# Gathering an expert's token rows whole and copying them to the quarter layout on ScalarE

### What does this kernel compute?

```python
def moe_ffn(x, w_router, b_router, w_e1, b_e1, w_e2, b_e2):
    xt = x.reshape(T, D)                                  # T = 512, D = 1024
    logits = xt @ w_router + b_router
    top_val, top_idx = lax.top_k(logits, TOP_K)           # TOP_K = 4 of 32 experts
    gate = jax.nn.softmax(top_val, axis=-1)
    # for each expert e, over the tokens xb that chose it:
    hb = xb @ w_e1[e] + b_e1[e]                           # 1024 -> 2048
    y = clamped_swiglu(hb) @ w_e2[e] + b_e2[e]            # 1024 -> 1024
    # each token sums gate * y over its 4 experts
h = layer_norm(DEEPNORM_ALPHA * h + ffn, ln2_g, ln2_b)
```

### What was edited?

The gather takes whole rows of 4 KB: one indirect DMA for an expert, into a new tile `rows_in`, whose partition 32 b + t holds token t of block b. ScalarE then copies the 16 pieces of 32 partitions by 256 columns into the quarter layout (`xq`), and VectorE's transpose waits for these copies. The gather for the next expert waits until the copies have read `rows_in`. The index table has one column for an expert in place of four, made by one more small matmul. `rows_in` takes 4 KB of each partition, and the scratch for the descriptors of dynamic DMAs goes from 8192 to 4096 bytes. One semaphore is merged into another in the mixers' part.

```diff
+        rows_in = sb("rows_in", D)
...
         XTAB_AT = 2
-        SLOTS_AT = XTAB_AT + NB * N_ITER
+        SLOTS_AT = XTAB_AT + N_ITER
...
+            step(nc.gpsimd.memset(slot_rows, 1.0))
+            srv = slot_rows.rearrange("p (b t) -> p b t", b=NB)
+            step(nc.gpsimd.affine_select(out=srv, in_=srv, compare_op=ALU.is_equal, fill=0.0, base=0,
+                                         pattern=[[-1, NB], [-NB, TB]], channel_multiplier=1))
...
             step(nc.gpsimd.memset(xg, 0.0))
+            step(nc.gpsimd.memset(rows_in[:], 0.0))
             pool.wait_ge(x1_stored, 16 * NT)
...
-            def gather_rows(at_rows):
-
-                for b in range(NB):
-                    pool.indirect_dma_start(out=xq[:, b, :], out_offset=None, in_=x1_quarters,
-                                            in_offset=bass.IndirectOffsetOnAxis(ap=at_rows[:, b:b + 1], axis=0),
-                                            bounds_check=S * CG - 1, oob_is_err=False).then_inc(xg_landed, 16)
-
-            def gather(it):
-
-                pool.wait_ge(xT_turned, it - 1)
-                own_wait()
-                nc.gpsimd.tensor_copy(idx[:], x_table[:, bass.ds(it * NB, NB)]).then_inc(idx_ready, 1)
+            def gather(it, first=False):
+
+                if first:
+                    pool.wait_ge(xg_landed, 16)
+                else:
+                    pool.wait_ge(x_moved, 16 * it - 32)
+                    own_wait()
+                nc.gpsimd.tensor_copy(idx[:, 0:1], x_table[:, bass.ds(it, 1)]).then_inc(idx_ready, 1)
                 pool.wait_ge(idx_ready, it - 1)
                 own_wait()
-                gather_rows(idx)
+                pool.indirect_dma_start(out=rows_in[:], out_offset=None, in_=x1_dram,
+                                        in_offset=bass.IndirectOffsetOnAxis(ap=idx[:, 0:1], axis=0),
+                                        bounds_check=S - 1, oob_is_err=False).then_inc(xg_landed, 16)
...
+            def move_rows(it):
+
+                act.wait_ge(xg_landed, 16 * it)
+                act.wait_ge(xT_turned, it - 1)
+                for b in range(NB):
+                    for g in range(CG):
+                        act.activation(xq[TB * g:TB * (g + 1), b, :], rows_in[TB * b:TB * (b + 1), YW * g:YW * (g + 1)], ACT.Copy).then_inc(x_moved, 1)
+
...
-            with act.Fori(1, n_it) as it:
+            move_rows(2)
+            with act.Fori(1, n_it - 2) as it:
                 turn(it)
+                move_rows(it + 2)
+            turn(n_it - 2)
+            turn(n_it - 1)
...
-            xtv = x_table.rearrange("p (n b) -> p b n", b=NB)
-            step(nc.vector.tensor_scalar(xtv, ps[:, 1, :].rearrange("p (b n) -> p b n", b=NB), 1.0 / TOPK, -0.375, ALU.mult, ALU.add))
-            nc.vector.tensor_scalar(x_table, x_table, float(CG), quarter[:, 0:1], ALU.mult, ALU.add).then_inc(tables_ready, 1)
+            nc.vector.tensor_scalar(x_table, ps[:, 0, 0:N_ITER], 1.0 / TOPK, -0.375, ALU.mult, ALU.add).then_inc(tables_ready, 1)
...
-                dve.wait_ge(xg_landed, it1 * (16 * NB) + (16 - 32 * NB))
+                dve.wait_ge(x_moved, it1 * 16 - 32)
                 nc.vector.memset(stat[:, 70:71], 0.0)
                 nc.vector.transpose(xT, xq.rearrange("p b (j a) -> p a b j", a=KD)).then_inc(xT_turned, 1)
...
                 pe.wait_ge(slots_read, 1)
+                pe.wait_ge(tables_ready, 1)
+                mm(ps[:, 0, 0:N_ITER], slot_rows, slots_f, start=True, stop=True)
...
-    nc = bacc.Bacc("TRN2", target_bir_lowering=False, num_devices=1, dynamic_dma_scratch_size=8192)
+    nc = bacc.Bacc("TRN2", target_bir_lowering=False, num_devices=1, dynamic_dma_scratch_size=4096)
```

More of the change, by code:

```diff
@@ L271, in build_program @@
         two_folds = spread[:, 0:2 * E]
+        slot_rows = P1[:, IOTA_AT + P + TOPK * E + E:IOTA_AT + P + TOPK * E + E + P]
         place_oh = cut(gate_area, 0, NT * TOPK, P)
@@ L395, in build_program @@
         h0T_ready = sem("h0T_ready")
-        chan_tr = sem("chan_tr")
         chan_ready = sem("chan_ready")
@@ L465, in build_program @@
         xg_landed = sem("xg_landed")
+        x_moved = sem("x_moved")
         w1_landed = [sem(f"w1_landed{k}") for k in range(PAIRS)]
@@ L823, in _ @@
             n_it = pool.snap(pool.value_load(more_iter[0:1, 0:1], min_val=0, max_val=(ROUNDS - 1) * E) + E)
-            gather(2)
+            gather(2, first=True)
             step(nc.gpsimd.iota(token_row, pattern=[[1, S]], base=0, channel_multiplier=0, allow_small_or_imprecise_dtypes=True))
@@ L934, in _ @@
                 else:
-                    act.wait_ge(chan_tr, 1)
+                    act.wait_ge(ln0_tr, 2)
                     act.activation(chan[:, 0:CHANNEL_ROWS], ps[:, 3, 0:CHANNEL_ROWS], ACT.Copy).then_inc(chan_ready, 1)
@@ L1765, in _ @@
                     pe.wait_ge(ln0_cols_ready, 1)
-                    nc.tensor.transpose(ps[:, 3, 0:CHANNEL_ROWS], chan_rows[0:CHANNEL_ROWS, :], ident[0:CHANNEL_ROWS, 0:CHANNEL_ROWS]).then_inc(chan_tr, 1)
+                    nc.tensor.transpose(ps[:, 3, 0:CHANNEL_ROWS], chan_rows[0:CHANNEL_ROWS, :], ident[0:CHANNEL_ROWS, 0:CHANNEL_ROWS]).then_inc(ln0_tr, 1)
                 v_product(2 * i + 1)
```

### Where does the old version spend its time?

One profiled execution on the slowest core, in us unless ns is written; L12 is line 12 of the kernel. 1 busy time (PEld: TensorE's weight loads), 2 busy tenths in 40 slices (PEclk: granted clock), 3 DMA queues, 4 the chain that ended last, 5 costly groups with the idle time before them and its releaser, 6 DMA issues.

```text
span 1534.6 us, 30274 instructions
## 1 busy us (share of the span) xinstructions
PE 1404.2 (92%) x12510; PEld 728.1 (47%) x12511; DVE 691.3 (45%) x1242; ACT 162.8 (11%) x309; POOL 337.0 (22%) x395
## 2 busy tenths in 40 slices
PE   7999999999999998999987788897789899999987
PEld 6887666668874633343332223333233334434432
DVE  5168465424335774354354334433444334434455
ACT  4112332211110120000000000000000000000002
POOL 1060000000000043233333322332233222323212
PEclk9999999999999999999999999999999999999999
DMA  6543100353327599999999999999999999999997
GB/s 215 188 132 93 38 0 1 87 167 96 96 70 314 226 361 414 421 423 421 423 424 421 422 422 424 422 422 423 423 422 422 423 422 425 423 422 421 423 402 280
DMA packets 98102, 478.52 MB, mean 312 GB/s; under 512 B 14820, under 2 KB 61316, under 8 KB 72968
## 3 DMA queue, kind: packets, MB, share of 16 engines
q1 hardware_dynamic: 84352, 458.73, 74.1%
q0 software_dynamic: 12080, 16.64, 3.0%
q10 hardware_dynamic: 1624, 2.51, 0.4%
HBM read 471.17 MB, written 23.08 MB: 322 GB/s over the span
## 4 chain that ended last, share of the span: by engine, by line
PE 72%; DMA 23%; issue 3%; DVE 1%; POOL 0%; SPq 0%; ACT 0%; DVEq 0%; POOLq 0%
PE ps L2028 26%; DMA big<-in_w_e 21%; PE ps L1720 15%; PE ps L2073 13%; PE ps L1708 4%; PE ps L1924 4%; PE ps L1804 2%; PE ps L1855 2%; PE ps L1866 2%; PE ps L1824 1%; DMA big<-expert_rows 1%; PE ps L1873 1%; PE ps L1834 1%; PE ps L1983 1%; PE ps L1691 0%
## 5 line engine op out<-in xcount | busy, mean ns | idle before, releaser
L2028 PE MATMUL ps<-big,rest 128*32 128x512 f32 x5024 | 558.6, 597 | 75.2 <-DMA big<-in_w_e 55.2
L2028 PEld LDWEIGHTS ps<-big,rest 128*32 128x32 f32 x5024 | 161.5, 110 | 458.3 <-issue 457.9
L2073 PE MATMUL ps<-big,rest 128*32 128x256 f32 x4992 | 285.9, 380 | 28.0 <-DMA big<-in_w_e 23.3
L2073 PEld LDWEIGHTS ps<-big,rest 128*32 128x32 f32 x4992 | 171.8, 110 | 150.9 <-issue 45.7
L1546 DVE MEMSET stat<- 128x1 f32 x30 | 1.8, 59 | 468.1 <-PE ps L2028 468.1
L789 POOL DMA_INDIRECT rest<-x_rows,idx x120 | 148.2, 1235 | 56.5 <-issue 31.8
L805 POOL DMA_INDIRECT expert_rows<-rest,slot x120 | 119.5, 996 | 56.6 <-issue 31.9
L1058 ACT ACTIVATE rest<-rest 128x1024 f32<-128x1024 f32 x32 | 33.9, 1060 | 896.9 <-DVE rest L1525 837.9
L797 POOL COPY idx<-P 128x4 uint32 (+1 forms) x30 | 5.6, 186 | 434.4 <-DVE rest L1547 425.8
L765 POOL IOTA P<- 128x128 f32 x1 | 0.2, 244 | 344.5 <-DVE rest L1372 344.5
L1562 DVE TENSOR_TENSOR rest<-ps,rest 128x1024 f32<-128x1024 f32 x32 | 39.2, 1225 | 64.5 <-PE ps L2073 61.9
(11 more groups left out here) (341 smaller groups left out, 1265.5 us busy)
## 6 DMA issues: line engine op xcount, KB each, us to landing
big<-in_w_e SPq DMA_DIRECT2D x187, 2048.0 KB, 25.2
rest<-in_w_in SPq DMA_DIRECT2D x14, 1024.0 KB, 5.6
big<-expert_rows SPq DMA_DIRECT2D x4, 2048.0 KB, 15.4
gate_area<-in_w_in SPq DMA_DIRECT2D x8, 512.0 KB, 4.7
rest<-in_w_in SPq DMA_DIRECT2D x8, 512.0 KB, 4.7
big<-in_w_out SPq DMA_DIRECT2D x1, 4096.0 KB, 12.7
gate_area<-in_w_e SPq DMA_DIRECT2D x2, 2048.0 KB
X<-in_x SPq DMA_DIRECT2D x4, 512.0 KB, 9.2
```

What stands on the lines that cost most here:

```text
L2028: last = mm(ps[TB * g:TB * (g + 1), h0 + b, :], rows[:, k, b, :], quarter_of(k, g), start=(k == 2 * order[0]), stop=(k == 2 * order[-1] + 1))
L2073: last = mm(ps[TB * g:TB * (g + 1), 4 + b // 2, YW * (b % 2):YW * (b % 2 + 1)], acts[:, k, b, :], rows_of(k, g), start=(first and k == 0), ...
```

### How fast was the old version?

| | before |
|---|---|
| time, median of 3 runs | 1537.51 us (1535.0 to 1538.17) |
| time of the profiled execution | 1536.31 us |
| span of the profiled execution | 1534.6 us |
| TensorE busy (matmul) | 1404.2 us, 92% |
| VectorE busy | 691.3 us, 45% |
| ScalarE busy | 162.8 us, 11% |
| GpSimd busy | 337.0 us, 22% |
| chain that ended last | TensorE 72%, DMA 23% |
| DMA | 478.52 MB in 98102 packets |

### Faster or slower?

New time over old: 1.0061, so slower.

The changed kernel takes 1546.39 us (median of 4 runs, 1544.59 to 1546.95), the kernel before 1537.24 us (1535.0 to 1538.17): ratio 1.0061, 95% interval 1.0048 to 1.0074. It is 9.2 us slower. The profiled execution has a span of 1544.1 us.

A forecast was written before the change was run, and what follows sets the result against it. The DMA engines streaming the experts' weights were taken as the bound; 39 us on the loaded half, less 4 for longer rows, meant 12 us more, 1549.5 us, less 2.5 hidden: 1547 us, range 1533 to 1555.

The forecast's parts named there:

- The experts' stage is bound by DMA, and work on the other engines costs nothing.: From about 560 us the DMA engines bound; ScalarE copies, 6.6 us an expert, lie beside this path and add nothing.
- The smaller scratch does no harm.: Scratch for dynamic DMA descriptors: it holds fewer, but fewer are in flight, so no time was added.
- If partitions belong to engines, one half carries most of the gather: Gather landing in partitions 0 to 63: 23 x 1.7 is 39 us, less 4, so 12 us more on that half.
- The prediction's share of 85%: Estimated part of the gather on the loaded half of the engines, from 2.45 blocks of 64 records per expert.
- its price of 23 us for the whole gather: Gathers as half of the software queue's 3.0%: 1.5% of 1534.6 us, 23 us on every engine.
- Longer rows save 2.5 us, or 4 where the loaded half has most of them.: Gather: 4 KB rows costing as little per MB as the weights save 2.5 us; 4 us on the loaded half.
- The other half's idleness and TensorE's own long stretches hide 2.5 us.: Weight stream: these two hide some 2.5 us of the loaded half's extra time, taken off 1549.5 us.
- The way to the other side, descriptors dealt out evenly: Gather: only 2.5 us saved, 1535 us, or 1532 with less contention; chances: within 0.2% 0.19, faster by more 0.20.

### Why was the prediction right?

The main cause of the measured 9.2 us is where the whole rows land. An expert's rows fill partitions from 0 up, so 1769 of 1930 gathered rows went to partitions 0 to 63, and the DMA path of that half then paced the weight stream. With the landing place alone changed, to 966 and 964 rows, and everything else of the change kept, the kernel took 1530.83 us in place of 1546.39: the imbalance costs 15.6 us. With the imbalance put on the other half the kernel took 1545.27 us, on the same chip as the even one; by this pair it is 14.4 us. The rest of the change gains 6.4 us by the medians, and 5.2 us (2.9 to 7.4) by the ratio of the even kernel to the one before on its own chip.

- **The experts' stage is bound by DMA, and work on the other engines costs nothing.** This held, though the rate is not at 421 to 425 GB/s in every slice from 560 us on, as the prediction reads it: the last two are at 402 and 280. ScalarE's busy time rose from 162.8 to 362.4 us and GpSimd's fell from 337.0 to 221.1 us. The copies ended 12.5 us before the transpose that needs them. With the copies kept, even halves and 1 KB rows gathered by four issues, the time was 1537.75 us, the same as before (ratio 1.0003, 0.9994 to 1.0012).
- **The smaller scratch does no harm.** This held: alone it gave 1537.11 us (ratio 1.0002, 0.9992 to 1.0012).
- **If partitions belong to engines, one half carries most of the gather; priced at 23 us x 0.7, some 16 us, before what longer rows save.** The mechanism held; that the size came out is in part luck. That the engine follows from the partition was an estimate that no row of before could show; kernels that differ only in the landing place show that the half counts. The loaded half has 966, 1115 or 1769 rows, and the times are 1530.83, 1533.78 and 1546.39 us: 15.6 us for 803 rows more, and 2.95 us for 149, which is not clear of the noise. Worked out: 803 rows of 4096 bytes over 8 engines, at a sixteenth of 426 GB/s each, take 15.4 us; 149 rows take 2.9 us. With the imbalance turned over, onto partitions 64 to 127, the kernel took 1545.27 us, so it is the unevenness and not a special half. The prediction's share of 85% was too low, as the inputs give 92%, and its price of 23 us for the whole gather was too high: 1930 rows of 4 KB at 426 GB/s take 18.6 us. With the right share its price would have given 19 us. The two errors nearly cancelled.
- **Longer rows save 2.5 us, or 4 where the loaded half has most of them.** The direction was right and the size too small: the even kernel is 5.2 to 6.4 us faster than the one before, and the low end of the interval, 2.9 us, is just above the 2.5 us forecast for it. With its gather cut into 1 KB rows again, by four issues, the gain was gone (1537.75 us). The term was priced from the software queue's own share of time per MB, and that share went only from 3.0% to 2.9%. So the larger part of the cost of short rows fell elsewhere; that it fell on the weight stream beside them is argued and not shown. Nor is it known whether the length of the rows or the number of issues counts, as the run changed both; the packets of the profile changed only by 16 for each issue that was saved.
- **The other half's idleness and TensorE's own long stretches hide 2.5 us.** No run shows this. The imbalance cost 14.4 to 15.6 us where 15.4 us is the full cost worked out, so at most about 1 us was hidden, which is no more than the runs of one kernel differ by. The sum of before had +16 for the imbalance, -4 for longer rows and -2.5 for hiding; measured are +14.4 to +15.6, -5.2 to -6.4, and nothing seen for the last. The hiding that was not seen stood in for a saving that was too small: the predicted 1547 us is closer to the 1546.39 us measured than its terms are.
- **The way to the other side, descriptors dealt out evenly, at 1532 to 1535 us.** It did not come: which half a row is written to set the cost, 14.4 to 15.6 us. The kernel that makes the load even itself ended there, at 1530.8 us.

The Trainium skill, "DMA: Bandwidth & Descriptors", section "The descriptor swizzle", gives engines 0 to 7 the partitions 0 to 63 of a plain 128-partition transfer, and 8 to 15 the rest. The gathers behave in this way as to halves: 1546.39 and 1545.27 us with either half loaded, 1530.83 us with both alike. Even halves sufficed although partitions 0 to 31 took 960 rows and partitions 32 to 63 only 6. With eight adjacent partitions for each engine, four engines would have carried those 960 rows in this kernel as in the changed one, and the 15.6 us would not have come back; the runs rule that out. The profile does not show single engines, so whether an engine or a path into that half of SBUF is what fills up is not told apart, and the finer assignment in groups of four partitions was not tried.

Why does the rate hold until 1000 us and fall only then? A reading that fits, but that was only argued: the lightly loaded half runs ahead on the weight transfers already issued, so all engines are busy and the rate stays up, while each transfer is complete only when its slower half is. SyncE issues the next transfers as buffers come free, so the lead has an end; then the light half idles and the rate falls to 413 GB/s. The starts of the transposes agree: beside the kernel with even halves the changed one was already 6.1 us behind at expert 18 (1022.35 against 1016.25 us), though its rate up to 1000 us was 424 GB/s beside 423, 11.1 us behind at expert 25 and 13.7 us at expert 32.

### What carries over to other kernels?

In a stage that streams weights at the full DMA rate, count a small indirect transfer by the partitions that its valid rows hit and not by its bytes alone: on one half, 803 rows of 4 KB more than in an even split cost 14.4 to 15.6 us. Where the filled part of a tile varies, spread the valid rows over both halves; here a changed order of four blocks turned a kernel that was 0.6% slower than before into one that is 0.3% faster. One issue with long rows in place of four with short ones is worth having (5.2 to 6.4 us here), but only with the landing place kept even.

### What did the runs show of the hardware?

- A gather's cost on the DMA path depends on the half of the partitions that it writes: 64 partitions loaded with 92% of the rows cost 14.4 to 15.6 us over an even split, on either half (1546.39 and 1545.27 us against 1530.83). Within a half the split does not matter in this way: 960 rows on partitions 0 to 31 and 6 on 32 to 63 gave the 1530.83 us.
- A stage can lose time with its DMA rate unchanged: up to 1000 us the changed kernel moved 424 GB/s against 422 before, yet it was 4.8 us behind at the transpose that starts at 1022.35 us (1017.56 us before).
- Cutting 7.9 MB of gathered rows (1930 of 4 KB) from 4 KB into 1 KB pieces, with four issues for one, cost 5.7 us by the ratios (6.9 us by the medians) beside a stream of 458.73 MB, though the software queue's own share rose only by 0.1% of the span.
- Half the scratch for dynamic descriptors changed neither the time (ratio 1.0002) nor the issue's length (1235 ns).
